# Attention to the memory with its output projection by heads, and a feed-forward norm with its weight taken beside the squares

**Trace summary.** One profiled execution on the slowest core, in us unless ns is written; L12 is line 12 of the kernel. 1 busy time (PEld: TensorE's weight loads), 2 busy tenths in 40 slices (PEclk: granted clock), 3 DMA queues, 4 the chain that ended last, 5 costly groups with the idle time before them and its releaser, 6 DMA issues.

```text
span 891.4 us, 13063 instructions
## 1 busy us (share of the span) xinstructions
PE 835.6 (94%) x5359; PEld 742.7 (83%) x5359; DVE 598.5 (67%) x942; ACT 449.6 (50%) x791; POOL 94.9 (11%) x105
## 2 busy tenths in 40 slices
PE   4998999889999999989998999999976999999897
PEld 3876887769999888879987798999765999999685
DVE  5777667766666745657568677746766589997543
ACT  4655556535555634364475446543465545554332
POOL 6000000000000000000300000000000255555000
PEclk9999999999999999999989999999999899999999
DMA  9644544454555555364754233235522355555451
GB/s 272 235 159 142 179 141 153 137 206 142 179 175 180 187 188 190 131 236 130 230 177 160 88 120 99 95 104 180 189 94 95 101 184 189 190 189 181 150 189 47
DMA packets 84939, 142.94 MB, mean 160 GB/s; under 512 B 4962, under 2 KB 43136, under 8 KB 84880
## 3 DMA queue, kind: packets, MB, share of 16 engines
q1 hardware_dynamic: 82704, 137.11, 47.2%
q0 software_dynamic: 2016, 4.93, 1.9%
q10 hardware_dynamic: 160, 0.07, 0.0%
HBM read 140.53 MB, written 1.05 MB: 159 GB/s over the span
## 4 chain that ended last, share of the span: by engine, by line
PE 66%; DVE 20%; ACT 7%; DMA 3%; issue 2%; POOL 0%; POOLq 0%; DVEq 0%; ACTq 0%
PE PS L1088 63%; DVE low_r L2039 10%; PE PS L1097 3%; ACT high L1613 2%; DVE WK_f L2047 2%; DMA low_f<-in_w_up_dram 2%; ACT WK_f L1610 2%; DVE AR_f L2039 1%; DVE AR_r L2039 1%; DVE AR_f L2047 1%; ACT AR_r L1613 1%; DMA low_f<-in_w_in_dram 1%; ACT XN L1610 1%; DMA low_f<-in_w_xq_dram 1%; DVE WK_f L2043 1%
## 5 line engine op out<-in xcount | busy, mean ns | idle before, releaser
L2039 DVE TENSOR_TENSOR low_r<-low_f,high 128x1024 fp32r<-128x1024 f32 x254 | 321.5, 1312 | 99.6 <-ACT high L1613 99.5
L1613 ACT ACTIVATE high<-low_f 128x1024 fp32r<-128x1024 f32 (+1 forms) x262 | 255.6, 1029 | 88.3 <-DMA low_f<-in_w_down_dram 40.3
L1088 PE MATMUL PS<-HTh,high 128*128 128x256 f32 x888 | 255.3, 288 | 1.8 <-DVE HTl_r L2039 1.8
L1088 PE MATMUL PS<-HTl_r,high 128*128 128x256 f32 x888 | 252.7, 285 | 0.0
L1088 PE MATMUL PS<-HTh,low_r 128*128 128x256 f32 x856 | 243.6, 285 | 0.0
L1088 PE MATMUL PS<-high,AR_r 128*128 128x512 f32 (+1 forms) x656 | 197.5, 384 | 4.8 <-DVE low_r L2039 2.5
L1088 PEld LDWEIGHTS PS<-HTh,high 128*128 128x128 f32 x888 | 171.5, 193 | 3.7 <-issue 2.8
L1088 PEld LDWEIGHTS PS<-HTl_r,high 128*128 128x128 f32 x888 | 171.4, 193 | 0.1
L1088 PEld LDWEIGHTS PS<-HTh,low_r 128*128 128x128 f32 x856 | 165.1, 193 | 0.0
L1088 PEld LDWEIGHTS PS<-high,AR_r 128*128 128x128 f32 (+1 forms) x656 | 119.7, 185 | 29.9 <-issue 5.2
L1088 PE MATMUL PS<-low_r,AR_r 128*128 128x512 f32 (+1 forms) x328 | 124.3, 381 | 0.0
(11 more groups left out here) (173 smaller groups left out, 847.7 us busy)
## 6 DMA issues: line engine op xcount, KB each, us to landing
low_f<-in_w_in_dram SPq DMA_DIRECT2D x41, 1024.0 KB, 5.2
low_f<-in_w_up_dram SPq DMA_DIRECT2D x38, 1024.0 KB, 5.1
low_f<-in_w_down_dram SPq DMA_DIRECT2D x27, 1024.0 KB, 4.9
low_f<-in_w_out_dram SPq DMA_DIRECT2D x8, 1024.0 KB, 5.0
low_f<-in_w_xkv_dram SPq DMA_DIRECT2D x4, 1024.0 KB, 5.6
low_f<-in_w_branch_gla_dram SPq DMA_DIRECT2D x2, 1024.0 KB, 5.8
low_f<-in_w_branch_nsa_dram SPq DMA_DIRECT2D x2, 1024.0 KB, 5.0
low_f<-in_w_xq_dram SPq DMA_DIRECT2D x2, 1024.0 KB, 5.3
```

Source lines behind the costliest of these rows:

```text
L1088: return nc.tensor.matmul(o, l, r, start=start, stop=stop, skip_group_check=True)
L1613: return nc.scalar.activation(o, i, ACT.Copy, bias=0.0, scale=1.0)
L2039: return nc.vector.tensor_tensor(o, a, b, op)
```

**Old kernel.**

- median of 3 runs: 891.46 us (891.33 to 900.15)
- the profiled execution, its own time: 893.22 us
- its span: 891.4 us
- mean granted TensorE clock: 0.981 of full speed
- TensorE busy: 835.6 us, 94%
- VectorE, ScalarE, GpSimd busy: 67%, 50%, 11%
- chain that ended last: TensorE 66%, VectorE 20%, ScalarE 7%, DMA 3%

**Computes.**

```python
def memory_cross_attention(h, mem_n, w_xq, w_xkv, w_xo):
    q = (h @ w_xq).reshape(B, S, 4, 128) * (128 ** -0.5)      # S = 256
    k, v = jnp.split(mem_n @ w_xkv, 2, axis=-1)               # M = 256
    p = jax.nn.softmax(jnp.einsum('bshd,bmhd->bhsm', q, k).astype(jnp.float32), axis=-1)
    o = jnp.einsum('bhsm,bmhd->bshd', p.astype(v.dtype), v).reshape(B, S, 512)
    return o @ w_xo

def conv_ffn(h, w_up, conv_w, conv_b, w_down):                # w_up 1024 x 5632
    u, g = jnp.split(h @ w_up, 2, axis=-1)
    u_pad = jnp.pad(u, ((0, 0), (2, 0), (0, 0)))
    u = sum(conv_w[tap] * u_pad[:, tap:tap + S] for tap in range(3)) + conv_b
    return (jax.nn.gelu(u) * g) @ w_down

def second_block(x, mem, ...):                                # x is 256 x 1024, f32
    ...
    x = x + (mix @ w_out[l]).astype(x.dtype)
    mem_n = rms_norm(mem, ln_mem_g[l])
    x = x + memory_cross_attention(rms_norm(x, ln_x_g[l]), mem_n, w_xq[l], w_xkv[l], w_xo[l])
    x = x + conv_ffn(rms_norm(x, ln_ffn_g[l]), w_up[l], conv_w[l], conv_b[l], w_down[l])
    return rms_norm(x, ln_final_g)
```

**Modification.** The four heads' steps are laid down one by one in a new function `cross`. Each head's 128 rows of `w_xo` are multiplied as soon as this head's sum is there: a projection step has one of the four `k` in it and not all four. The halves of four weight units (two of `xo`, two of `up2`) are placed by hand between these steps. Head 3's queries come after the scores of heads 0 and 1. A copy of the norm's weight over all partitions is loaded by GpSimd's queue; VectorE multiplies the new rows with it right after the residual add, while ScalarE takes the squares, VectorE and ScalarE scale half a tile each by the root, and the turned tile goes from its bank straight to its two halves. Four banks of their own take the four turned groups. In the raw norms, the inverse of row tile 0 comes right after its sums. A dummy exponential loads its table behind the square root of `xscale`.

```diff
-    def quad(self, key, q, bank=None, evac=False):
+    def quad(self, key, q, bank=None, evac=False, halved=False):
+
 
         uses = [(bank or self.big)((key, 2 * q + b, 0)) for b in range(2)]
         for k0 in (0, 4):
@@ -340,12 +342,17 @@
                 if k0 == 4 and evac:
                     self.toggle ^= 1
                     use.eng = "act" if self.toggle else "dve"
-                self.step("quad", key=key, j=2 * q + b, u=u, k0=k0, m0=0, h=1, c=256 * b, use=use, last=k0 == 4)
+                hs = (0, 1)
+                if halved and b == 1 and k0 == 4:
+                    self.step("quad", key=key, j=2 * q + b, u=u, k0=k0, m0=0, h=1, c=256, use=use, last=False, hs=(0,))
+                    yield
+                    hs = (1,)
+                self.step("quad", key=key, j=2 * q + b, u=u, k0=k0, m0=0, h=1, c=256 * b, use=use, last=k0 == 4, hs=hs)
                 if b == 1:
                     self.done(use.full if k0 == 4 else None)
                 yield
                 if b == 0:
-                    self.ahead(u + 3)
+                    self.ahead(u + (1 if halved else 3))
                     self.lows()
...
     def raw_norm(self, stage, key):
         while ("given", key, 1, 0) not in self.U:
             yield
@@ -453,9 +439,11 @@
                 self.turn_ht(stage, i, j, "X", self.small)
                 self.step("raw_squares", key=key, i=i, j=j)
                 self.turn_lo(stage, i, j)
+                if j == 1:
+                    self.step("raw_inverse", i=i)
+                if stage == 3 and i == j == 1:
+                    self.step("xscale")
                 yield
-        for i in range(2):
-            self.step("raw_inverse", i=i)
...
@@ -696,31 +684,101 @@
                 self.step("nsa_v", n=n - 1)
                 yield
 
-    def xattn(self, h):
+    def scores(self, h):
         self.xbank(("xs", h))
         self.step("xat_s", h=h)
-        yield
-        self.step("xat_w", h=h)
-        yield
+
+    def turned_weights(self, h):
         self.tp(("xt", h))
         self.step("xat_t", h=h)
-        yield
+
+    def head_sum(self, h):
         self.ob(("xv", h))
         self.step("xat_v", h=h)
-        yield
-
-    def ffn_norm(self):
+
+    def head_out(self, us, *parts):
+
+        for k, i, j in parts:
+            use = self.U["xo", i, j]
+            self.step("tiles", key="xo", u=us[j], k0=0, i=i, j=j, use=use, last=k == 3, ks=(k,))
+            if k == 3 and i == 1:
+                self.done(use.full)
+
+    def cross(self, rest):
+
+
         for i in range(2):
-            while ("given", "xo", i, 1) not in self.U:
-                yield
-            self.step("warm")
-            self.step("rms", i=i, src="x4")
-            yield
-            self.step("scaled", stage=4, i=i)
-            for g in range(2):
-                self.turn_ht(4, i, g, "XN", self.small)
-                self.turn_lo(4, i, g)
-                yield
+            for j in range(2):
+                self.big(("xo", i, j))
+        x0, x1, later = self.n_split, self.n_split + 1, self.n_split + 2
+        for q in range(2):
+            self.high_part(x0, q)
+        for h in range(2):
+            self.scores(h)
+            self.step("xat_e", h=h)
+        self.step("xat_w", h=0)
+        for _ in rest:
+            pass
+        self.step("xat_w", h=1)
+        self.high_part(x1, 0)
+        self.low_part(x0, 0)
+        self.turned_weights(0)
+        self.scores(2)
+        self.low_part(x0, 1)
+        self.head_sum(0)
+        self.turned_weights(1)
+        self.step("xat_e", h=2)
+        self.scores(3)
+        self.step("xat_w", h=2)
+        self.step("xat_e", h=3)
+        self.head_sum(1)
+        self.high_part(x1, 1)
+        self.step("xat_w", h=3)
+        self.low_part(x1, 0)
+        self.low_part(x1, 1)
+        self.n_split = self.n_low = later
+        us = [self.take("xo", a, more=0) for a in range(2)]
+        self.head_out(us, (0, 0, 0), (0, 1, 0))
+        self.turned_weights(2)
+        self.high_part(later, 0)
+        self.head_out(us, (1, 0, 0), (1, 1, 0))
+        self.head_sum(2)
+        self.low_part(later, 0)
+        self.turned_weights(3)
+        self.high_part(later, 1)
+        self.head_out(us, (0, 0, 1), (1, 0, 1))
+        self.low_part(later, 1)
+        self.head_sum(3)
+        self.step("warm")
+        self.high_part(later + 1, 0)
+        self.head_out(us, (2, 0, 0), (2, 0, 1), (3, 0, 0), (3, 0, 1))
+        self.step("ffn_sums", i=0)
+        self.high_part(later + 1, 1)
+        self.head_out(us, (2, 1, 0), (3, 1, 0), (0, 1, 1), (1, 1, 1), (2, 1, 1))
+        self.step("ffn_scaled", i=0)
+        self.head_out(us, (3, 1, 1))
+        self.step("ffn_sums", i=1)
+        self.ffn_turn(0, 0)
+        self.step("ffn_scaled", i=1)
+        self.ffn_turn(0, 1)
+        for g in range(2):
+            self.step("ffn_low", i=0, g=g)
+        for g in range(2):
+            self.ffn_turn(1, g)
+            self.step("ffn_low", i=1, g=g)
+        for q in range(2):
+            self.low_part(later + 1, q)
+        self.n_split = self.n_low = later + 2
+
+    def ffn_turn(self, i, g):
+        self.use(("ht", 4, i, g), [4 + 2 * i + g])
+        self.step("ffn_turn", i=i, g=g)
+
+    def high_part(self, u, q):
+        self.step("split_hi", u=u, parts=(q,))
+
+    def low_part(self, u, q):
+        self.step("split_lo", u=u, parts=(q,))
 
...
             self.step("mix", half=half)
-        self.weave(self.chain(self.given("out2", self.tiles("out2", 8)), self.quad("xq", 0, evac=True)),
+        self.step("load_ffn_gain")
+        self.toggle ^= 1
+        queries = self.quad("xq", 0, evac=True, halved=True)
+        self.weave(self.chain(self.given("out2", self.tiles("out2", 8)), itertools.islice(queries, 4)),
                    self.raw_norm(3, "out2"), 1.0)
-        self.step("xscale")
-        self.all(self.staggered(self.xattn, 4))
-        self.weave(self.given("xo", self.tiles("xo", 4)), self.ffn_norm(), 1.0)
+        self.cross(queries)
         for j in range(11):
             for p in range(2):
                 self.fbank(("up2", j, p))
...
             def tiles(s):
                 key, i, k0, use = s["key"], s["i"], s["k0"], s["use"]
                 w = weights(s["u"])
-                if k0 == 0:
+                if k0 == 0 and 0 in s["ks"]:
                     open_bank(use)
                 src = {"out": MT, "out2": MX, "xo": OX}[key]
-                for k in range(4):
+                for k in s["ks"]:
                     unit_ready(s["u"], k)
                     if key == "out":
                         pe.wait_ge(*U["mT", i, k0 // 4].read)
@@ -1309,7 +1378,7 @@
                             s["last"] and k == 3)
                 if s["last"]:
                     m.then_inc(use.full[0], 1)
-                elif i == 1:
+                elif i == 1 and key != "xo":
                     m.then_inc(s_unit, 1)
...
+            def ffn_turn(s):
+                i, g = s["i"], s["g"]
+                use = U["ht", 4, i, g]
+                pe.wait_ge(s_fsa if g else s_fsc, i + 1)
+                open_bank(use)
+                for k in range(4):
+                    at = 512 * g + 128 * k
+                    m = tr(bank(use)[:, 128 * k:128 * k + 128], XN[:, i, at:at + 128])
+                m.then_inc(use.full[0], 1)
...
                 fn(XRS, st[:, 112:114], ACT.Sqrt, scale=SC * SC).then_inc(s_xrs, 1)
-
-            def xat_s(s):
+                fn(eps[:, 1:2], eps[:, 0:1], ACT.Exp)
+
...
+            def ffn_sums(s):
+                i = s["i"]
+                for j in range(2):
+                    h = slice(512 * j, 512 * j + 512)
+                    act.wait_ge(*U["xo", i, j].read)
+                    fsum(SQX[:, i, h], X[:, i, h], ACT.Square, st[:, 4 * i + j:4 * i + j + 1]).then_inc(s_fsq, 1)
+
+            def ffn_scaled(s):
+                i = s["i"]
+                act.wait_ge(s_finv, i + 1)
+                fn(root(i), st[:, 4 * i + 2:4 * i + 3], ACT.Sqrt).then_inc(s_frt, 1)
+                act.wait_ge(s_frt, i + 1)
+                act.wait_ge(s_fxg, 2 * i + 2)
+                fn(XN[:, i, 512:1024], XN[:, i, 512:1024], ACT.Copy, scale=root(i)).then_inc(s_fsa, 1)
+
+            def ffn_turn(s):
+                i, g = s["i"], s["g"]
+                use = U["ht", 4, i, g]
+                act.wait_ge(*use.full)
+                act.wait_ge(*U["xq", 1, 0].full)
+                cp(HT[:, 4 * g:4 * g + 4, i * 128:i * 128 + 128].hi,
+                   bank(use).rearrange("p (k n) -> p k n", k=4)).then_inc(s_fth, 1)
...
                     tt(xo, bank(use), xo, ALU.add).then_inc(use.read[0], 1)
+                if s["key"] == "xo":
+                    h = slice(512 * j, 512 * j + 512)
+                    dve.wait_ge(s_fg, 16)
+                    dve.wait_ge(*use.read)
+                    tt(XN[:, i, h], xo, FG[:, h], ALU.mult).then_inc(s_fxg, 1)
...
+            def ffn_scaled(s):
+                i = s["i"]
```

(88 more changed lines are left out.)

**Predicted.** TensorE was taken as the run's bound (94% busy), but idle at waits in the changed stretch. Shrinking that from 39.5 to about 30 us, with half a microsecond taken back, gave 9 us less: 882 us, range 877.5 to 886.5.

**Effect.** Change in run time: -1.1%.

The changed kernel takes 882.5 us (median of 3 runs, 881.9 to 882.61) against 891.46 us. The medians are 9.0 us apart; the ratio is 0.9891 with a 95% interval of 0.9858 to 0.9924, about 9.7 us less. The forecast was 882 us.

What follows compares the result with a forecast made beforehand.

Steps and rivals of the forecast that it cites:

- The sum: Whole kernel: the stretch's shrinkage, with half a microsecond taken back, makes 9 us less, so 882 us.
- the stretch: First scores to second feed-forward's first matmul, head 3's queries included: claimed to shrink from 39.5 to about 30 us.
- the wait that was to remain before the feed-forward: TensorE ahead of the second feed-forward: a wait of about 5 us claimed to remain after the change.
- Projection matmuls in the waits between the heads: TensorE's small waits between heads in the attention: some 3 us claimed to be taken by projection matmuls.
- Head 3's queries in the first wait: TensorE's 2.90 us wait before head 0's transposes: these queries (1.4 us) claimed to fill part of it.
- The output projection waits for weight halves: Output projection after the heads: two pairs of low_r, 2.36 and 2.27 us, between residual adds claimed to hold it up.
- I count no gain in clock: Feed-forward's first matmuls: claimed to run again at 0.41 instead of 0.28 us after the remaining wait; clock gain put at none.
- The norm's end: Waits of 4.39 and 1.41 us: weighting (0.69 us, twice) gone, tile 0's norm hidden under tile 1's projection, scaling shared.
- The strongest way to the other side: Heads: fixed order makes TensorE wait for VectorE's late halves, 2.4 us a unit, four units; 9 us eaten, 892 us.

**Why the prediction was right, and where two of its steps were not.**

**The main cause.** The change takes idle time from TensorE between the last queries and the second feed-forward. From those queries to the feed-forward's first output the kernel before needed 47.47 us, 12.75 of them idle; the changed one needs 37.69 us, 4.25 of them idle. These 9.8 us are about the timed gain (ratio 0.9891, so 9.7 us; medians 891.46 and 882.5 us). They are three parts: 4.2 us of idle time between the steps of the heads (waits of 5.4 us became 1.2), 4.3 us of idle time for the norm (7.4 became 3.0), and 1.3 us by which the same matmuls took less time, as the clock was higher. With head 3's queries and the whole projection put back where they were and everything else kept, the length was 43.84 us and the ratio 0.9961: filling the waits of the heads gives 6.15 us (4.8 of them idle time, 9.02 to 4.25 us, and 1.4 clock). The other 3.6 us are the waits for the norm, which were already down to 3.0 us in that kernel, less 0.6 us of longer waits between the heads. What in the rest of the change brings them (the new norm, the order around it, the places of the weight halves) was not tried apart, but for the weight's place.

**The sum was right, in part by luck.** The forecast was that the stretch up to the feed-forward's first matmul falls from 39.5 to about 30 us, and, with half a microsecond taken back for full queues, that the kernel gains 9 us. The stretch measured 29.76 us, and the kernel 882.5 us against a forecast of 882. But idle time alone gives 8.5 us; the 1.3 us of the clock, which the forecast put at nothing, make up the difference. And the wait that was to remain before the feed-forward was given as about 5 us; it measured 3.0 us, in three pieces (0.81, 1.57 and 0.65).

**Projection matmuls in the waits between the heads: right, a little over-sized.** The forecast gave these small waits some 3 us. They were 2.5 us (0.36, 0.76, 0.69 and 0.69) and are 0.4 us now, so 2.1 us of idle time went. Undoing this step in the changed kernel cost more than it had brought: with the projection put behind all heads 3.8 of the 9.8 us were lost (ratio 0.9933), as waits of 0.67, 1.50 and 0.69 us appeared, the longest behind a rounding of a weight half, and a fall of the clock that made the last weighted sum 2.07 instead of 1.02 us.

**Head 3's queries in the first wait: 1.4 us of the sum that don't show by themselves.** The wait did shrink, from 2.90 to 0.78 us: the queries fill 1.4 us of it, and from the first score to head 0's transposes it is 4.10 us now and not 4.79. With only the queries put back first, the kernel ran at 0.9889, not told apart from the changed one. The wait of 2.79 us and a low clock behind it returned and made the stretch 2.4 us longer, but the low clock at the start of the feed-forward was gone, and its first part took 6.03 instead of 7.93 us. When the projection was behind the heads as well, the queries' place was worth 2.4 us (43.84 against 41.47). So the idle time is really filled, and what it brings hangs on where the clock falls.

**"The output projection waits for weight halves": this step failed.** It was read from the chain that ended last, which had two pairs of `low_r` between residual adds. But the waits of TensorE in that part were for softmax weights (1.1 us after the first), for ScalarE's copies (1.4 us) and for the norm of row tile 0 (1.56 us), and for no weight half. The chain was the path to a residual add, not to a projection matmul. It did go on to the norm of row tile 0: the split put off that add by about 1.4 us (an estimate: it started at 677.51 us, and the 24 matmuls up to it, at 0.23 us each from 670.61 us, ended at about 676.1). But a second path nearly as long lies beside it, as the scaling of row tile 0 stands in VectorE's queue behind row tile 1's first residual add, and with the halves away TensorE still waited 1.45 us for that norm. With two units' halves moved under the heads in the kernel before, and nothing else changed, it became slower (ratio 1.0068): the copy of a head's turned weights stood behind 2.00 us of rounding on ScalarE, and TensorE waited up to 2.50 us for it. So placing the halves well matters because placing them badly costs; their move by itself gives nothing that was seen.

**"I count no gain in clock": this step failed too, by a little.** Before, the clock fell to 0.50 from about 658.7 to 662.1 us, after the idle 2.90 us, and the scores and the sum behind it took 1.91 and 1.55 us instead of 1.10 and 1.13. In the changed kernel it stays at 1.00 there. With the wait of the kernel before filled by four matmuls of no use, the clock also stayed at 1.00, and the part from head 0's transposes to the norm's was 1.2 us shorter, of which the end gave 0.45 back. The forecast's other half held: the first matmuls of the feed-forward ran at 0.41 us again. The Trainium skill describes such a clock in "TensorE: Matmul & The Clock Gate", Part 1: the array is gated between 1.2 and 2.4 GHz by how busy the engine has been. The trace agrees in its two levels, 0.50 and 1.00, and in the fall after an idle time (2.90 us in the kernel before).

**The norm's end: right, with the weight as one part of it.** The forecast took the weighting off the path (0.69 us, twice). Put back behind the transposes it cost 0.76 us up to the feed-forward's first matmul and 0.34 us up to its first output, and in the timed runs (0.9904) nothing that can be told. In idle time it was more: 1.8 of the 4.3 us that the waits for the norm lost, offset by a clock that was low for half as long in that trace. The rest shows in the traces: from the end of the last residual add to tile 1's transposes it was 4.10 us before (684.83 to 688.93) and is 2.12 us now (676.33 to 678.45). Before, ScalarE began tile 1's squares 1.26 us after that add, behind a rounding of tile 0 (686.09); now it begins those of the first half 0.46 us ahead of the add's end (675.87). And the first transposes wait for half a tile's scaling only (0.49 us on VectorE instead of 0.75). And tile 0's transposes, behind the projection now, no longer hold it for 1.56 us; they wait 0.81 us there. These were read from the traces, not tried by themselves.

**The strongest way to the other side**, VectorE reaching halves late in a fixed order, did not come about in this order: TensorE's waits between head 0's transposes and the projection's end add up to 0.4 us, apart from the first one. VectorE was busy for 21.0 and ScalarE for 20.0 of the 25 us from 655 us on. That a fixed order can do such harm shows in the kernel with only the halves of two units moved under the heads, which was 0.7% slower, though there it was ScalarE's rounding that held a copy up.

**What to carry to other kernels.**

A chain through many small dependent steps (softmax by heads) can be filled with the product that uses its results, cut by head, as soon as each head is done; count the idle time of TensorE over the whole stretch before and after, up to a point behind it where the clock is full again. A rounding or split on the chain that ended last is no proof that TensorE waits for it: read TensorE's own waits too, and look for the next path behind the piece. Background work of 2 us put ahead of a 0.6 us copy in an in-order queue cost more here than it brought, so it has to be placed piece by piece. Where one trace shows a gain or a loss, split it into idle time and the time of the same matmuls: the second part can be the clock of that execution.

**What the runs showed of the hardware that I had not expected.**

The low clock can move rather than go. Three kernels waited alike at the end of the stretch (0.8 and 1.6 us ahead of the norm's transposes). The changed kernel had the clock at 0.50 there, from about 678.5 to 685.3 us. The one with the projection behind all heads and the one with the queries first had it at 1.00; in them it had fallen some 20 us earlier (666.0 to 672.8 and 658.1 to 661.5 us). With both edits at once it fell early and again at the end. What decides this isn't shown by one trace of each, and it need not be the kernel: 22 executions of the unchanged kernel before had mean granted clocks of 0.973 to 0.988 and took 896.47 to 888.70 us. It made the feed-forward's first part 7.93 or 6.03 us long, a difference of 1.9 us where the whole gain is under 10.
